# Silu on ScalarE in place of tanh and a product on VectorE, in the experts of a decoder layer

**Profiler page.** How to read it: one execution, slowest core, us unless ns; L and a number is a source line. 1 busy time by engine, 2 the same in 40 slices (tenths; PEclk the granted TensorE clock), 3 DMA queues, 4 the chain that set the end, 5 groups by cost and what they waited for, 6 DMA issues and landing times.

```text
span 2689.3 us, 33220 instructions
## 1 busy us (share of the span) xinstructions
PE 2372.7 (88%) x10108; PEld 1835.1 (68%) x10109; DVE 1727.6 (64%) x1627; ACT 1226.6 (46%) x1121; POOL 438.0 (16%) x358
## 2 busy tenths in 40 slices
PE   6888787975799989999899999999999989999981
PEld 3654456771587768788688778777877867788870
DVE  4543323543568686766866776787677687766695
ACT  2334322122445464544644654565455464544462
POOL 1000000015112111311111311131112111310122
PEclk8988888965799989999999999999999999999995
DMA  8211330353678797966986886899689698876697
GB/s 265 84 48 63 102 102 28 108 187 146 244 244 287 236 348 252 292 216 215 365 263 216 292 301 209 271 343 305 205 267 331 221 352 267 282 232 226 223 335 277
DMA packets 315613, 621.65 MB, mean 231 GB/s; under 512 B 25863, under 2 KB 37127, under 8 KB 315579
## 3 DMA queue, kind: packets, MB, share of 16 engines
q1 hardware_dynamic: 295978, 562.37, 59.1%
q0 software_dynamic: 17280, 54.61, 9.7%
q10 hardware_dynamic: 2320, 4.21, 0.4%
HBM read 576.38 MB, written 44.75 MB: 231 GB/s over the span
## 4 chain that ended last, share of the span: by engine, by line
PE 69%; DVE 8%; DMA 8%; issue 6%; ACT 5%; POOL 2%; ACTq 1%; SPq 0%; DVEq 0%; POOLq 0%
PE bank L1845 17%; PE bank L1847 17%; PE bank L1846 17%; DMA rawA<-in_expert_w_dram 5%; PE bank L1617 4%; PE bank L1618 4%; PE bank L1619 4%; PE bank L1589 3%; DVE wlo L1460 2%; ACT whi L1000 2%; PE bank L1857 1%; POOL slot_d L680 1%; PE bank L1826 1%; PE bank L1774 1%; DMA rawB<-in_expert_w_dram 1%
## 5 line engine op out<-in xcount | busy, mean ns | idle before, releaser
L1845 PE MATMUL bank<-whi,xTh 128*128 128x512 f32 x1632 | 648.4, 397 | 9.1 <-issue 6.5
L1847 PE MATMUL bank<-whi,xTl 128*128 128x512 f32 x1632 | 647.4, 397 | 0.0
L1846 PE MATMUL bank<-wlo,xTh 128*128 128x512 f32 x1632 | 645.0, 395 | 0.0
L1460 DVE TENSOR_TENSOR wlo<-rawA,whi 128x2048 fp32r<-128x2048 f32 x213 | 487.6, 2290 | 243.7 <-ACT whi L1000 242.8
L1460 DVE TENSOR_TENSOR wlo<-rawB,whi 128x2048 fp32r<-128x2048 f32 x210 | 479.2, 2290 | 229.0 <-ACT whi L1000 228.9
L1000 ACT ACTIVATE whi<-rawA 128x2048 fp32r<-128x2048 f32 x213 | 406.7, 1914 | 306.9 <-PE bank L1847 215.9
L1000 ACT ACTIVATE whi<-rawB 128x2048 fp32r<-128x2048 f32 x210 | 398.3, 1913 | 279.0 <-PE bank L1847 192.6
L1845 PE MATMUL bank<-whi,HTh 128*128 128x512 f32 x816 | 337.8, 414 | 67.3 <-DVE HTl L1528 67.3
L1845 PEld LDWEIGHTS bank<-whi,xTh 128*128 128x128 f32 x1632 | 308.1, 189 | 85.6 <-issue 10.6
L1846 PEld LDWEIGHTS bank<-wlo,xTh 128*128 128x128 f32 x1632 | 307.9, 189 | 72.3
L1847 PEld LDWEIGHTS bank<-whi,xTl 128*128 128x128 f32 x1632 | 307.6, 189 | 71.9
(11 more groups left out here) (250 smaller groups left out, 2503.8 us busy)
## 6 DMA issues: line engine op xcount, KB each, us to landing
rawA<-in_expert_w_dram SPq DMA_DIRECT2D x213, 1024.0 KB, 7.4
rawB<-in_expert_w_dram SPq DMA_DIRECT2D x213, 1024.0 KB, 9.8
b1s<-in_expert_b_dram SPq DMA_DIRECT2D x142, 256.0 KB, 4.7
rawA<-in_w_ada_dram SPq DMA_DIRECT2D x24, 1024.0 KB, 5.5
h_d<-T SPq DMA_DIRECT2D x9, 512.0 KB, 2.9
rawA<-in_w_in_dram SPq DMA_DIRECT2D x8, 512.0 KB, 5.8
rawA<-in_w_out_dram SPq DMA_DIRECT2D x4, 1024.0 KB, 5.3
T<-in_x_dram SPq DMA_DIRECT2D x16, 256.0 KB, 2.9
```

Of the source, the lines that this page charges most:

```text
L1460: V.tensor_tensor(unit_lo(v), (rawA if v % 6 < 3 else rawB)[:, v % 3, :], unit_hi(v).bitcast(f32), ALU.subtract).then_inc(e_lo, 1)
L1845: mm(dst, ah[:, blk, k0 + k, :], wh, start=k0 + k == 0, stop=False)
L1846: mm(dst, ah[:, blk, k0 + k, :], wl, start=False, stop=False)
L1847: last = mm(dst, al[:, blk, k0 + k, :], wh, start=False, stop=end and k == KU - 1)
```

**Timings so far.**

| | before |
|---|---|
| median of 3 runs | 2692.23 us (2686.93 to 2695.79) |
| the profiled execution | 2691.3 us, span 2689.3 us |
| TensorE (PE) busy | 2372.7 us, 88% |
| VectorE (DVE) busy | 1727.6 us, 64% |
| ScalarE (ACT) busy | 1226.6 us, 46% |
| moved by DMA | 621.65 MB, 231 GB/s over the span |

**Task.**

```python
D_MODEL = 1024; SEQ = 1024; N_EXPERTS = 32; TOP_K = 4; D_FF_EXPERT = 1024; MOE_BLOCK = 128
SWIGLU_LIMIT = 7.0; SWIGLU_ALPHA = 1.702

def clamped_swiglu_expert(xb, w1, b1, w2, b2):
    hgu = xb @ w1 + b1
    g, u = jnp.split(hgu, 2, axis=-1)
    g = jnp.minimum(g, SWIGLU_LIMIT)
    u = jnp.clip(u, -SWIGLU_LIMIT, SWIGLU_LIMIT)
    return ((u + 1.0) * (g * jax.nn.sigmoid(SWIGLU_ALPHA * g))) @ w2 + b2

# tokens sorted by expert, in blocks of 128; each block's result is multiplied by
# its tokens' routing weights and added to their rows:
    y = lax.map(run_block, (x_blocks, block_e)).reshape(n_slots, d)
    y = y * slot_w[:, None].astype(y.dtype)
    out = jnp.zeros((n_tok + 1, d), y.dtype).at[slot_tok].add(y)[:n_tok]
```

**Modification.** ScalarE writes Silu of alpha g, which is alpha g times the sigmoid of alpha g, to `th`. VectorE's product (1 + tanh) g and its semaphore are gone; the product with u + 1 reads `th` in place of `g_sb` and waits for ScalarE itself. The factor left over, 1/alpha in place of 1/2, is in the routing weights, which are computed once.

```diff
@@ ScalarE, experts, v in (2, 6)
                             act.wait_ge(e_g, 4 * p + at(i, blk))
-                            A(th[:, blk, :], g_sb[:, blk, :], ACT.Tanh, scale=ALPHA / 2).then_inc(e_th, inc)
+                            A(th[:, blk, :], g_sb[:, blk, :], ACT.Silu, scale=ALPHA).then_inc(e_th, inc)
@@ VectorE, routing weights
-            link(V.tensor_scalar(pair[:, :, 1].bitcast(f32), n3(w4), 0.5, None, ALU.mult))
+            link(V.tensor_scalar(pair[:, :, 1].bitcast(f32), n3(w4), 1.0 / ALPHA, None, ALU.mult))
@@ VectorE, experts
-                    if v in (3, 7):
-                        for blk in blocks:
-                            dve.wait_ge(e_th, 4 * p + at(i, blk))
-                            V.scalar_tensor_tensor(g_sb[:, blk, :], th[:, blk, :], 1.0, g_sb[:, blk, :],
-                                                   ALU.add, ALU.mult).then_inc(e_gs, inc)
@@ VectorE, experts, v in (4, 8)
                             dve.wait_ge(e_u, 4 * p + at(i, blk))
-                            dve.wait_ge(e_gs, 4 * p + at(i, blk))
-                            V.scalar_tensor_tensor(u_sb[:, blk, :], u_sb[:, blk, :], 1.0, g_sb[:, blk, :],
+                            dve.wait_ge(e_th, 4 * p + at(i, blk))
+                            V.scalar_tensor_tensor(u_sb[:, blk, :], u_sb[:, blk, :], 1.0, th[:, blk, :],
                                                    ALU.add, ALU.mult).then_inc(e_H, inc)
```

More of the change, by code:

```diff
@@ L313, in decoder_kernel @@
         e_th = sem("e_th")
-        e_gs = sem("e_gs")
         e_H = sem("e_H")
```

**After the run.** The edit hardly moved the run time (+0.23%).

| | before | after |
|---|---|---|
| median of 20 runs | 2692.06 us (2686.2 to 2697.41) | 2697.3 us (2693.89 to 2706.52) |
| ratio of the times | | 1.0023, interval 1.0015 to 1.0030 |
| span of the profiled execution | 2689.3 us | 2694.2 us |
| VectorE busy | 1727.6 us | 1668.0 us |
| ScalarE busy | 1226.6 us | 1319.0 us |

A forecast was written before the change was run, and what follows sets the result against it. TensorE was taken to bound passes of two blocks; in 19 passes of one block, with DMA engines full, TensorE waits for HTl. Saving 11.4 us, less 1.3 us at most for a table load, left 10: 2692 - 10 = 2682 us, range 2669 to 2696.

The forecast's parts named there:

- would stand ahead of the first Silu, where ScalarE waits 2.2 us for g anyway: ScalarE, each pass: a Silu table load per pass would fall in the wait for g; a load took 1.28 us.
- the product's removal brings 0.60 us in each of 19 passes, 11.4 us: Passes of one block: without VectorE's gate product HTl starts 0.60 us earlier, 19 x 0.60 = 11.4 us in sum.
- Nothing behind it holds TensorE back more: Behind HTl in passes of one block: VectorE's other products lie before waits for DMA or for TensorE.
- Where a pass of two blocks follows another of two, nothing was gained or lost: The 16 passes of two blocks: TensorE is the bound, busy 66.2 of 67 us, so a product less gives nothing.
- Silu costs what tanh does: ScalarE: Silu should cost about what tanh does, 617 ns on average.
- The way to a slower kernel: Table reloaded before each pass's second Silu, in the chain to HTl: 24.4 us more, less 11.4, about 2705 us; slower 0.13.

**Why the prediction was wrong.**

The forecast was 2682 us, between 2669 and 2696; the kernel takes 2697.3 us, and took 2692.06 us before.

**The main cause: ScalarE reloads its function table twice in each of the 35 passes.** Silu's table is not the one that the passes begin with, and each pass got one load ahead of its first copy of a weight and one ahead of its first Silu, 70 in all of 1283 ns each. With one small Silu ahead of the passes, which leaves a single load outside them, the kernel took 2687.07 us (0.9979 of before) in place of 2697.3 us (1.0023): by these ratios the loads cost 12 us, twice the 5.7 us that the removed product then brings.

**One load per pass "would stand ahead of the first Silu, where ScalarE waits 2.2 us for g anyway", and so cost nothing: this step failed, twice.** The prediction looked for a load at the Silu alone. A second one stood at the head of the pass, ahead of the copy of unit 3, where ScalarE is the chain: the copies behind it feed VectorE, and VectorE frees the raw buffers for the next transfers. The kernel before with that head load alone took 2701.23 us, 9 us more, and in the passes of one block the first transfer of a weight was issued 1.24 to 1.33 us later after the last output of the pass before (12.31 in place of 11.03 us in the pass looked at). And the load at the Silu did not run during the wait: the trace shows ScalarE idle for 2.14 us until g was there, and then the load. In 19 of the 35 passes this load began after such a wait, 39 us in all: it stands behind the wait of the instruction that needs it.

The Trainium skill, page "ScalarE activation tables: per-element evaluation and per-set limits", section "Table sets in the compiler and the runtime", says that the back end places the table loads per block, for the longest run of functions that one table serves. The trace agrees on the place, a load at the head of each pass, also in the tanh kernel with a Sqrt ahead of the passes, which got one load per pass. It does not agree that the run served is the longest: Silu's table serves the copies too, as the kernel with the small Silu ahead has no load within its passes, and yet the changed kernel loads one table for the first copies and another for the Silu. The measurement decides; why the copies got a table of their own no run here shows.

**That the product's removal brings 0.60 us in each of 19 passes, 11.4 us: the mechanism was right, the size was not.** `HTl`, the low part of the transposed hidden vector, does start sooner after VectorE's bias of g, by 0.60 us in the pass looked at (3.52 in place of 4.12 us) and by 0.56 us in the mean of the 19 passes of one block. But the kernel without loads within its passes gained 5.7 us (interval 2.7 to 8.9), and the product put back into the changed kernel, where it computes nothing of use, cost 6 us. "Nothing behind it holds TensorE back more" was the false sentence: VectorE's hidden vector of the second half, which stands behind one more `wlo` and so behind a landing weight, came only 0.17 us sooner in the mean (7.92 us after the same bias, 8.09 before), and the `HTl` made from it 0.24 us sooner. With that work moved ahead of the `wlo`, the two gained 0.65 and 0.70 us, and removing the product was worth some 11 us, 2680.65 against 2691.39 us. At which of its waits TensorE gave up the other half of the gain is less clear: its waits at the transposes of the second half rose only from 4.9 to 7.1 us in sum.

**What held.** Where a pass of two blocks follows another of two, nothing was gained or lost: 70.4 us from pass to pass in both kernels, although each has both loads. Silu costs what tanh does, 625 against 620 ns. The way to a slower kernel was looked for in the right place, a load more in each pass, but at the wrong instruction: the one that was named, ahead of the second Silu, never came, and the copies between the Silus brought none.

**What stays open.** How the 12 us divide between the two loads. The head load alone cost 9 us with tanh, a rough figure, as those nine times lie between 2697.46 and 2710.29 us; and with a small Silu at the head of each pass in the changed kernel, which leaves one load there, the time was 2700.67 us, no less than with both. That small Silu takes 0.20 us of each pass itself.

**What to carry to other kernels.**

Before a function on ScalarE is exchanged inside a loop, ask which table stands at the loop's entry and which at its end; if they differ, every turn may pay for loads, also ahead of plain copies, and one small call of the new function ahead of the loop can remove them all. A wait that ends on one engine often hides a second one close behind: before counting a saving once per pass, follow the next thing that TensorE needs and ask whether it moves as well. An engine that is busy for 49% of the span can still set the time: ScalarE's 1.28 us counted in passes that are short of weights, where its copies lead to the next transfer, and not between passes where TensorE had 66 of 67 us of work.

**What the runs showed of the hardware that was not expected.**

A table load takes 1283 ns here each time, shortest, median and longest of 35 alike, and the copy behind it starts 1.30 us after the load does. From the start of the last `y_sb` of a pass to the first `whi` of the next were 3.21 us before (805.31 to 808.52) and 4.52 us after (806.33 to 810.85), so that a switch cost 1.31 us in all at that place.

The Trainium skill, page "ScalarE: Activation LUTs", section "What ACT_TABLE_LOAD costs", gives the same 1283 ns and about 1380 ns more for draining the engine. The first figure agrees with this trace; the second does not show at the head of the pass, where ScalarE had been idle for 2.54 us ahead of the load (2.52 us before), and the measured 1.31 us decide here.

Seventy loads, 89.8 us of ScalarE's time, cost 12 us of the kernel's. The delay was neither free nor paid in full: TensorE's wait for `u_sb` was 70.8 us with the loads and 17.2 us without, and most of that came back as a shorter wait for `HTl`, 18.8 us with the loads and 68.6 us without.
